# Expert down product: two output tiles accumulated side by side, with the last contraction tile added at the end

## The diff under test

The down tiles 0 and 1 are accumulated over contraction tiles 0 to 6, tile 0 first, then tile 1; after that contraction tile 7 is added to each. Down tiles 2 to 7 are computed as before. The wait for `hid` that frees the second bank comes after the first seven contraction tiles of tile 0. The number of matmuls and of waits stays.

```diff
--- before.py
+++ after.py
@@ -2880,14 +2880,23 @@
                     ins = pe.transpose(ps_o[:, P * q:P * q + P], yt[:, 4 * half + q, P * a:P * a + P], g.ident[:, :])
                 ins.then_inc(outt_done, 1)
 
-            def product(dst, c, m, rhi, rlo, hidden_from=None, by_halves=False):
+            def down_part(e, dt, kks):
+                cols = slice(P * dt, P * dt + P)
+                for kk in kks:
+                    if dt == 0:
+                        pe.wait_ge(hlo_done, e * 8 + (kk + 1))
+                    for q, (w, r) in enumerate(((whi, hhi), (whi, hlo), (wlo, hhi))):
+                        mm = pe.matmul(ps_r[:, dt, 0:ROWS], w[:, 8 % RING, kk, cols], r[:, kk, :], start=(kk == 0 and q == 0),
+                                       stop=(kk == KD - 1 and q == 2))
+                if KD - 1 in kks:
+                    mm.then_inc(ring_done, 1)
+
+            def product(dst, c, m, rhi, rlo, by_halves=False):
 
                 cols = slice(P * m, P * m + P)
                 for kk in range(KD):
                     if by_halves and kk == KD // 2:
                         pe.wait_ge(xlo_done, 2)
-                    if hidden_from is not None:
-                        pe.wait_ge(hlo_done, hidden_from + (kk + 1))
                     for q, (w, r) in enumerate(((whi, rhi), (whi, rlo), (wlo, rhi))):
                         mm = pe.matmul(dst, w[:, c % RING, kk, cols], r[:, kk, :], start=(kk == 0 and q == 0),
                                        stop=(kk == KD - 1 and q == 2))
@@ -2915,16 +2924,23 @@
                         rows_out(e - 1, ft)
                     if left > 0:
                         rows_in(e + 1, ft)
-                for dt in range(KD):
+                pe.wait_ge(silu_done, e * 8 + 7)
+                if not first:
+                    pe.wait_ge(outt_done, e * 4)
+                pe.wait_ge(wlo_done, e * NCH + 9)
+                down_part(e, 0, range(KD - 1))
+                pe.wait_ge(hid_done, e * 8 + 7)
+                down_part(e, 1, range(KD - 1))
+                down_part(e, 0, range(KD - 1, KD))
+                down_part(e, 1, range(KD - 1, KD))
+                for dt in range(2, KD):
                     if dt < 4:
                         pe.wait_ge((silu_done, hid_done)[dt % 2], e * 8 + (7 + dt // 2))
                     else:
                         pe.wait_ge(yt_done, e * 8 + (dt - 3))
-                    if dt == 0 and not first:
-                        pe.wait_ge(outt_done, e * 4)
                     if dt % 2 == 0:
                         pe.wait_ge(wlo_done, e * NCH + (8 + dt // 2 + 1))
-                    product(ps_r[:, dt % 4, 0:ROWS], 8 + dt // 2, dt % 2, hhi, hlo, e * 8 if dt == 0 else None)
+                    product(ps_r[:, dt % 4, 0:ROWS], 8 + dt // 2, dt % 2, hhi, hlo)
                     if left > 1 and dt == 5:
                         compact(e + 2)
                     if left == 0 and 2 <= dt < 5:
```

## What the kernel has to compute

```python
def expert_choice_ffn(h, w_router, w_gate, w_up, w_down):
    ...
    gate, idx = lax.top_k(jnp.swapaxes(affinity, 1, 2), cap)
    xe = jax.vmap(lambda hb, ib: hb[ib])(h, idx)
    hid = jax.nn.silu(jnp.einsum('becd,edf->becf', xe, w_gate)) * jnp.einsum('becd,edf->becf', xe, w_up)
    ye = jnp.einsum('becf,efd->becd', hid, w_down) * gate[..., None].astype(h.dtype)
    ...
```

## The kernel as it stood

| | before |
|---|---|
| median of 3 (lowest to highest) | 2225.26 us (2223.17 to 2226.98) |
| span of the profiled execution | 2219.3 us |
| TensorE matmul busy | 2141.9 us (97%) |
| VectorE busy | 1367.9 us (62%) |
| ScalarE busy | 1003.6 us (45%) |
| mean granted TensorE clock | 0.987 |
| all waits of the weight load on `hlo` | 5.5 us in 16 waits |

### Its profile

The page is one execution under the profiler, slowest core; times in us unless marked ns, Lnnn a source line. Parts: engine busy times, 40 slices in busy tenths (PEclk is TensorE's granted clock), DMA queues, the critical chain, the costliest instruction groups (busy, mean ns, idle before and its releaser), DMA issues.

```text
span 2219.3 us, 39700 instructions
## 1 busy us (share of the span) xinstructions
PE 2141.9 (97%) x15666; PEld 1996.0 (90%) x15666; DVE 1367.9 (62%) x2050; ACT 1003.6 (45%) x1760; POOL 258.8 (12%) x366
## 2 busy tenths in 40 slices
PE   6999999998999999799999999999999999999996
PEld 4878888896888888699999999999999999999995
DVE  3758445336888887865655665665556466555565
ACT  4743222125565554444444454454444444444653
POOL 1200000013222221200000000000000000000113
PEclk9999999999999999899999999999999999999998
DMA  9633444366344442356656566565656656566795
GB/s 296 238 109 119 137 146 145 103 213 229 115 135 134 151 157 100 114 173 199 205 165 202 195 178 191 189 215 157 205 190 188 189 184 212 166 193 197 261 304 186
DMA packets 320973, 398.69 MB, mean 180 GB/s; under 512 B 11726, under 2 KB 273758, under 8 KB 319070
## 3 DMA queue, kind: packets, MB, share of 16 engines
q1 hardware_dynamic: 293230, 299.27, 41.7%
q0 software_dynamic: 22624, 88.62, 13.3%
q10 hardware_dynamic: 5024, 9.50, 1.2%
HBM read 320.74 MB, written 77.14 MB: 179 GB/s over the span
## 4 chain that ended last, share of the span: by engine, by line
PE 51%; DMA 3%; DVE 2%; ACT 1%; issue 1%; POOL 0%; ACTq 0%; POOLq 0%; DVEq 0%
PE experts_ps_r L2892 48%; PE experts_ps_x L2870 1%; PE experts_ps_o L2880 1%; DMA out_y_sample<-experts_xg 1%; DMA out_y_sample<-experts_onehot 1%; DMA out_y_sample<-experts_xf 1%; PE experts_ps_i L2805 1%; ACT experts_whi L2973 0%; ACT experts_junk L3007 0%; DMA x<-kept_yo,experts_idx 0%; DVE experts_wlo L3135 0%; DVE experts_onehot L3146 0%; DMA experts_xg<-x,experts_idx 0%; POOL kept_raw L2771 0%; DVE kept_raw L3241 0%
## 5 line engine op out<-in xcount | busy, mean ns | idle before, releaser
L3135 DVE TENSOR_TENSOR experts_wlo<-kept_raw,experts_whi 128x2048 fp32r<-128x2048 f32 x192 | 439.8, 2291 | 388.7 <-ACT experts_whi L2973 388.6
L2892 PE MATMUL experts_ps_r<-experts_xhi,experts_whi 128*128 128x272 f32 x2048 | 603.0, 294 | 4.2 <-DVE experts_wlo L3135 3.0
L2892 PE MATMUL experts_ps_r<-experts_xhi,experts_wlo 128*128 128x272 f32 x2048 | 594.2, 290 | 0.0
L2892 PE MATMUL experts_ps_r<-experts_xlo,experts_whi 128*128 128x272 f32 x2048 | 590.1, 288 | 0.0
L2892 PEld LDWEIGHTS experts_ps_r<-experts_xhi,experts_whi 128*128 128x128 f32 x2048 | 386.5, 189 | 5.2 <-issue 3.0
L2892 PEld LDWEIGHTS experts_ps_r<-experts_xlo,experts_whi 128*128 128x128 f32 x2048 | 387.4, 189 | 0.0
L2892 PEld LDWEIGHTS experts_ps_r<-experts_xhi,experts_wlo 128*128 128x128 f32 x2048 | 386.0, 188 | 0.0
L2973 ACT ACTIVATE experts_whi<-kept_raw 128x2048 fp32r<-128x2048 f32 x192 | 366.1, 1908 | 0.0
L2892 PE MATMUL experts_ps_r<-experts_hhi,experts_whi 128*128 128x272 f32 x1024 | 301.3, 294 | 2.0 <-DVE experts_hlo L3308 1.9
L2892 PE MATMUL experts_ps_r<-experts_hhi,experts_wlo 128*128 128x272 f32 x1024 | 296.5, 290 | 0.0
L2892 PE MATMUL experts_ps_r<-experts_hlo,experts_whi 128*128 128x272 f32 x1024 | 294.9, 288 | 0.0
(11 more groups left out here) (547 smaller groups left out, 3199.5 us busy)
## 6 DMA issues: line engine op xcount, KB each, us to landing
kept_raw<-in_w_gate SPq DMA_DIRECT2D x64, 1024.0 KB, 5.3
kept_raw<-in_w_up SPq DMA_DIRECT2D x64, 1024.0 KB, 5.4
kept_raw<-in_w_down SPq DMA_DIRECT2D x64, 1024.0 KB, 5.3
shared_whalf<-in_w_ada SPq DMA_DIRECT2D x16, 1024.0 KB, 5.1
ssd_mz<-mixed SPq DMA_DIRECT2D x17, 768.0 KB, 8.9
mixed<-front_acc POOLq DMA_DIRECT2D x12, 1024.0 KB, 4.4
ssd_xs<-resid SPq DMA_DIRECT2D x17, 512.0 KB, 4.1
early_wa<-in_w_ada ACTq DMA_DIRECT2D x4, 2048.0 KB, 20.9
```

The source lines that it names most:

```text
L2892: mm = pe.matmul(dst, w[:, c % RING, kk, cols], r[:, kk, :], start=(kk == 0 and q == 0), stop=(kk == KD - 1 and q == 2))
L3135: dve.tensor_tensor(wlo[:, c % RING, :, :], raw[:, c % RAW, :, :], whi[:, c % RING, :, :].bitcast(F32), ALU.subtract).then_inc(wlo_done, 1)
```

## On the chip

Change in run time: +2.9%.

| | before | after |
|---|---|---|
| median | 2225.87 us (5 runs) | 2288.45 us (5 runs, 2287.47 to 2294.45) |
| ratio after/before | | 1.0293, 95% interval [1.0282, 1.0304] |
| profiled execution: time, span | span 2219.3 us | 2287.47 us, span 2285.8 us |
| mean granted TensorE clock | 0.987 | 0.979 |

The account below looks back on a forecast made before the run. TensorE was taken to bound the expert stage. Saving 3.6 us in experts 0 to 13 and giving back 0.75 us was rounded to about -3 us, forecasting 2222.0 us, range 2218.6 to 2225.4.

Parts of the forecast that it names:

- the stall on `hlo`: End of gate and up: TensorE waits about 0.26 us for hlo; gone in experts 0 to 13, saving 3.6 us.
- what the last two experts give back: Experts 14 and 15: removing 1.9 and 0.5 us waits buys nothing; a later ScalarE split may give back 0.75 us.
- crowds the splits behind it: In all other experts the first eviction comes about 2.4 us later, crowding the weight splits; no new wait expected.
- the way to the other side: Weight split, VectorE low parts, next load slip; TensorE waits about 0.5 us per expert, +5 us, 2230 us; slower: chance 0.05.

## Review

### Why the prediction was wrong

The prediction was 2222.0 us, range 2218.6 to 2225.4, with 0.05 on slower. The kernel took 2288.45 us against 2225.87 us for the kernel before, 2.9% more.

**The main cause.** The new order finishes the first down tile about 2.4 us later. ScalarE evicts it in program order, so the weight splits behind it, VectorE's share of them and the row indices of a coming expert come late, the indices by 1.7 us. The gather of these rows then meets VectorE's next 2.29 us split and is held: its first instruction takes 2.83 us and not 1.00. The rows land 4.5 us later where 1.7 us were spare. TensorE waits 2.2 to 3.6 us for them in each of 14 experts, 3.1 us on average, and then runs 10 to 15 matmuls at 1.2 GHz, another 1.3 to 1.5 us. With the stall on `hlo` gone, an expert still takes 4.49 us more, and the 14 experts 62.8 us. With only one of ScalarE's splits moved ahead of the late eviction, TensorE's new order kept, the time was 2220.87 us against 2223.99 us. With only the eviction made late, TensorE's old order kept, it was 2303.95 us. With the indices late but the split held until GpSimd was done with the gathers, it was 2227.51 us against 2223.15 us.

**Right: the stall on `hlo`.** The prediction held that 21 more matmuls ahead of contraction tile 7 cover every wait on the hidden low parts. They do; none of 16 is left. The price that it gave, 0.26 us in each of 14 experts, 3.6 us, fits: with one split moved ahead of the eviction, an expert took 77.03 us and not 77.31, 0.28 us less in the profiled executions.

**Not shown: what the last two experts give back.** The prediction let the 1.9 and 0.5 us of waits there buy nothing and took off 0.75 us, because a split on the chain that ended last waits behind the late eviction. From the last transposes of gathered rows to the end of the span it takes 134.7 us before, 136.0 us in the changed kernel and 136.3 us in the one with the split moved. The sign fits. But these are single executions, and the third has 1.6 us more although there the first split of the down tiles no longer waits for the eviction, so neither the size nor the reason is shown. The terms as written, -3.6 + 0.75, also give 2222.4 us and not 2222.0, which changes nothing.

**Wrong: "crowds the splits behind it; the weights of the fifth down tile have slack, so I expect no new wait".** This is the step that failed. It asked one consumer of ScalarE's and VectorE's queues, TensorE's next weights, which indeed hardly ran short: the weight load waited for their low parts once, 0.7 us, where it waited 0.6 us before. It did not ask the other: the row indices stand in VectorE's queue behind the same splits, and the gather behind them must land before the first transposes of the next expert. The trace of before had the number. The second gather starts at 1413.35, lands 5.7 us later, and TensorE reads it at 1420.77: 1.7 us of slack, of which the 0.26 us of the removed stall were to go, against a delay of the indices of 1.7 us. The row that the prediction should have read was GpSimd's.

**Wrong in size: the way to the other side.** It was named as the crowding that bites, by way of weights and loads, for 0.5 us per expert and +5 us. The direction was right, the link was another and the price nine times as high, 4.5 us, because two costs stood behind the slack that no wait in the trace of before could show: a gather held by a VectorE instruction, and the clock behind a stall of about 3 us.

**The hold.** In three kernels a gather that started inside a split of VectorE, an instruction with both inputs in SBUF, ended 0.8 to 0.9 us after it, while one that the split began beside took 0.96 to 1.00 us. The Trainium skill, SBUF — State Buffer, section "Who interferes with whom", says that a VectorE instruction with two SBUF inputs contends with a GpSimd instruction that reads SBUF, and that the one issued first goes through while the other blocks. By that rule, the traces agree. The same section of the Trainium skill infers that such a two-input instruction does not stall the generation of descriptors. Here the instruction held is an indirect gather, 2.83 us for 1.00, which does not fit that inference; whether its descriptors were held or its reading of the row indices from SBUF, no run tells.

**What stays open.** The 1.0 us by which the gather landed more slowly went away together with the collision, since the same edit also put off a weight load. The slower landings came where two weight loads were issued 3.0 to 4.0 us apart around the gathers and not 5.1 us or more, but no run moved a load alone. What decides whether the clock falls is open too: the length of the wait alone does not. Waits of 2.46, 2.47 and 2.71 us left it full, waits of 2.16 and 2.48 us did not.

### What to carry to other kernels

When an instruction moves later, list everything that stands behind its consumer in that engine's program order, and follow each item to the next thing TensorE waits for, a gather for the next round included; read the slack of each from its landing to its first use. A saving of 0.26 us per round is not worth a 2.4 us shift of an eviction until those slacks are known; if it is taken, put work that is already ready ahead of the late one, as one split moved on ScalarE turned +63 us into -3 us. And look at which instruction of VectorE runs when GpSimd issues: a small shift can turn a clean gap into a collision.

### What the runs showed of the hardware

- A GpSimd indirect gather of about 1.0 us that starts while a 2.29 us two-input VectorE instruction runs ends 0.8 to 0.9 us after that instruction: it took 2.83, 2.58 and 2.23 us in three kernels. Started 0.27 to 0.40 us before the VectorE instruction it took 0.96 to 1.00 us.
- A signal from a GpSimd no-op queued behind two gathers reached VectorE before the first was through: its split started 0.4 us into the first gather. From a 0.11 us fill it came behind both.
- Behind 3.0 us of idle TensorE's granted clock was 0.50 (1.2 GHz) for 15 matmuls of 272 columns, 0.227 us apart, then full again. Behind idle of 0.25 us it stayed at 1.00, and so it did behind 2.71 us in one expert of another run, where 2.48 us in a later expert brought it to 0.50. The Trainium skill, TensorE: Matmul & The Clock Gate, Part 1, says that an idle array falls to 1.2 GHz and returns to 2.4 GHz once it has been busy. By that rule, the trace agrees on the fall and the return.
